# Dense products of an encoder block in two row tiles of 64 partitions instead of one of 128

## The chip, the cores and the metric

The kernel runs on one core of one Trainium2 chip. The metric is the device time of one execution in microseconds (us); the kernel before takes 2383.43 us, the median of three runs from 2383.26 to 2383.95.

A core has five engines that run beside each other and wait for one another through semaphores: TensorE (PE in the profile, with its weight loads as PEld), VectorE (DVE), ScalarE (ACT), GpSimd (POOL) and SyncE (SP), which here issues most of the DMA transfers. TensorE multiplies a stationary operand, which is loaded first, by a moving operand that streams past it column by column, and adds the result into one of eight accumulators (PSUM banks) of 128 partitions by 512 float32.

## The reference

One layer of a bidirectional encoder on 512 tokens of width 2048, all in float32:

```python
h = _rmsnorm(x, g_mix) * (1 + sc1) + sh1
z = h @ w_in                       # latents, GQA q/k/v, gate_a, gate_b
o_a = _mla_attention(...)          # 8 heads, from the latents
o_b = _gqa_attention(...)          # 8 heads, 2 key/value heads
merged = sigmoid(gate_a) * (o_a @ w_br_a) + sigmoid(gate_b) * (o_b @ w_br_b)
x = x + gt1 * (merged @ w_out)
h2 = _rmsnorm(x, g_ffn) * (1 + sc2) + sh2
x = x + gt2 * _expert_choice_ffn(h2, ...)   # 16 experts, 64 tokens each
return _rmsnorm(x, g_final)
```

The dense products are `h @ w_in` (2048 by 6464), the two branch products (1024 by 2048 each) and `merged @ w_out` (2048 by 2048). The shift, scale and gate vectors (`sh1`, `sc1`, ...) come from a product of the conditioning vector with `w_ada`, which VectorE and TensorE compute beside the rest.

## The kernel before

The dense products are computed in a rounded float type (fp32r) that TensorE takes in one pass. To keep float32's precision each operand is split into a rounded part and a rest, and three products are added: hi x hi, lo x hi, hi x lo. ScalarE rounds a chunk of weights (`hi`, L1043) and VectorE subtracts to get the rest (`lo`, L1367).

A dense block, made by `dense_block`, fills four accumulators, banks 0 to 3, each 128 by 512. It goes over the contraction in chunks of 256 rows (two steps of 128, `kk`); a chunk of weights, 256 by 512, is a 512 KB transfer into a ring of eight stage buffers, and there are two buffers for its rounded parts. In each chunk the banks come one after the other: bank 0 gets its six matmuls (three passes by two steps), then bank 1, bank 2, bank 3. So a chunk has 24 matmuls and the bank that is filled last is bank 3. `weights_stationary` says which operand is loaded into the array; the gate blocks load the weights' columns (L606), the input and output blocks load the tokens (L608), and the branch blocks are as the gate blocks.

The blocks, in order: latents (L667, a routine of its own, `latent_chunk`, which the change leaves), three input blocks of eight chunks, eight gate blocks of eight chunks, then attention, then four branch blocks of two halves with four chunks each, then four output blocks of eight chunks, then routing and the experts. In the second input block each chunk has four small matmuls ahead of it (L704); in output blocks 2 to 4 transposes and routing products (L850, L856) stand between chunks; after a gate block come the matmuls of `later_columns` (L575), between the halves of a branch block `gate_row` (L832).

The order is written out by hand, each engine's program by itself. What orders them at a block are these semaphores: `acc_done` and `chunk_used` tell that a bank is complete (`chunk_used` also that a chunk's rounded weights may be overwritten), `acc_free` that a bank has been emptied. Who empties a bank depends on the block: ScalarE in the input blocks (L1134) and the gate blocks (sigmoid, L1157, with a DMA of the result, L1161), VectorE in the branch blocks (one product in the first half, L1653; product and sum in the second, L1655 and L1657) and the output blocks (product and sum, L1678 and L1680). In each of them the engine rounds the next block's first weight chunk right after bank 0:

```python
for b in range(4):
    wait_bank(dve, G_OUT // 4 + j, b, N_OUT + 8 * j + 8)
    V.tensor_tensor(m_tmp[:, :], bank[b][:, :], gt_row[:, ds(W * j, W)], ALU.mult).then_inc(acc_free, 1)
    ...
    if b == 0 and n_next is not None:
        lo(n_next, 0)
```

After the last output block the routing starts from `x1`, which the last of these sums completes.

Of the kernel before, what the change touches and what calls it, by code (L numbers as in the profile page):

```python
# [27 lines left out]
P = 128  # L28
# [14 lines left out]
NSTAGE, NSPLIT = 8, 2  # L43
# [9 lines left out]
KVW = KVR + ROPE  # L53
HALF = (QR + KVW) // 2
NCOR = 3
SC_USES = 32 // NADA

N_Z, N_GATE = 0, 40
# [50 lines left out]
def encoder_block(nc, x, c, w_ada, b_ada, g_mix, w_in, g_cq, g_ckv, w_uq, w_ukv, g_qn, g_kn,  # L109
# [24 lines left out]
    with ctx:  # L134
# [5 lines left out]
        start = arena_at  # L140
# [6 lines left out]
        def at(region, offset, name, shape, dt=F32):  # L147
            size = 4 * math.prod(shape[1:])
            assert offset + size <= sizes[region], (name, offset, size)
            return nc.alloc_sbuf_tensor_at(name, shape, dt, offset=base[region] + offset)  # L150
# [57 lines left out]
        junk = at("A", 32 * KB, "junk", [P, D])  # L208
        cor_tile = [at("C", 6656 * i, f"cor_tile{i}", [P, 4, HALF]) for i in range(NCOR)]
        cor_rows = at("C", 20 * KB, "cor_rows", [P, 2, HALF])  # L210
# [65 lines left out]
        bank = [ctx.enter_context(nc.psum_tensor(f"bank{i}", [P, W], F32)) for i in range(8)]  # L276

        def sem(name):
            return ctx.enter_context(nc.semaphore(name))
# [1 line left out]

        stage_full = [sem(f"stage_full{i}") for i in range(NSTAGE)]
        hi_ready, lo_ready, chunk_used = sem("hi_ready"), sem("lo_ready"), sem("chunk_used")
        acc_done, acc_free = sem("acc_done"), sem("acc_free")

        consts_in, ident_in, rows_in = sem("consts_in"), sem("ident_in"), sem("rows_in")
        x_in = [sem(f"x_in{t}") for t in range(T)]
# [9 lines left out]
        sc_used, sc_rows_ready, sc_col_done, sh_done = sem("sc_used"), sem("sc_rows_ready"), sem("sc_col_done"), sem("sh_done")  # L297
        cor_full = [sem(f"cor_full{i}") for i in range(NCOR)]
        sh32_ready, cor_used, cor_rows_ready, cor_done, cor_added = (
# [48 lines left out]
        def _(sp):  # L348
# [78 lines left out]
            for c8 in range(8):  # L427
                load_gqa(24 + c8)
                half, u = c8 // 4, c8 % 4
                if c8 < NCOR:  # L430
                    sp.wait_ge(hT_lo_ready, 2 * KD)
                else:
                    sp.wait_ge(cor_used, c8 - NCOR + 1)
                sp.dma_start(cor_tile[c8 % NCOR][:, :, :], w_in_v[:, 4 * u:4 * u + 4, HALF * half:HALF * (half + 1)])\
                    .then_inc(cor_full[c8 % NCOR], 16)

# [119 lines left out]
        def _(pe):  # L556
            mm = nc.tensor.matmul
# [6 lines left out]
            for j in range(ROWS):  # L564
                last = nc.tensor.transpose(bank[5][:, 160 + 3 * KG * j:160 + 3 * KG * (j + 1)], ffn_rows[:, :, j], ident[0:3 * KG, 0:3 * KG])
# [18 lines left out]
            def dense_block(n0, g0, chunks, k0, act_hi, act_lo, weights_stationary, ready=None, ready_from=0, before=None, free_from=None):  # L584


                for cc in range(chunks):
                    if before is not None:
                        before(cc)
                    if ready is not None:  # L590
                        pe.wait_ge(ready, ready_from + 2 * cc + 2)
                    pe.wait_ge(hi_ready, n0 + cc + 1)
                    s = (k0 // 2 + cc) % NSPLIT
                    for b in range(4):
                        if cc == 0:
                            pe.wait_ge(acc_free, (g0 if free_from is None else free_from) + b + 1)
                        passes = [(act_hi, w_hi), (act_lo, w_hi), (act_hi, w_lo)]
                        for i, (a, w) in enumerate(passes):
                            if b == 0 and i == 2:
                                pe.wait_ge(lo_ready, n0 + cc + 1 + NSTAGE)  # L600
                            for kk in range(2):
                                first = cc == 0 and i == 0 and kk == 0
                                end = cc == chunks - 1 and i == 2 and kk == 1
                                k = 2 * cc + kk + k0
                                if weights_stationary:
                                    last = mm(bank[b][:, :], w[:, s, kk, b * P:(b + 1) * P], a[:, k, :], start=first, stop=end)  # L606
                                else:
                                    last = mm(bank[b][:, :], a[:, k, b * P:(b + 1) * P], w[:, s, kk, :], start=first, stop=end)  # L608
                        if b == 3:
                            last.then_inc(chunk_used, 1)  # L610
                        elif cc == chunks - 1:
                            last.then_inc(acc_done, 1)


            for t in range(T):
                pe.wait_ge(xn_ready, t + 1)
                for i in range(4):
                    if t:
                        pe.wait_ge((xT_act, xT_dve)[i // 2], 2 * (t - 1) + i % 2 + 1)
                    for kk in range(4):  # L620
                        k = 4 * i + kk
                        last = nc.tensor.transpose(bank[i][:, kk * P:(kk + 1) * P], x_sb[:, t, k * P:(k + 1) * P], ident[:, :])
# [85 lines left out]
            def correction_rows(cc):  # L708
                if cc == 0:
                    pe.wait_ge(cor_rows_ready, 2)  # L710
                    for half, b in ((0, 6), (1, 4)):
                        mm(bank[b][:, 0:HALF], ones[:, :], cor_rows[:, half, :], start=True, stop=True).then_inc(cor_done, 1)

            dense_block(N_Z + 16, G_Z + 8, 8, 0, hT_hi, hT_lo, False, ready=hT_lo_ready, ready_from=KD, before=shift_ahead, free_from=G_Z + 4)
            dense_block(N_Z + 24, G_Z + 12, 8, 0, hT_hi, hT_lo, False, before=correction)
            dense_block(N_Z + 32, G_Z + 16, 8, 0, hT_hi, hT_lo, False, before=correction_rows)
            later_columns(ADA_FIRST)
            dense_block(N_GATE, G_GATE, 8, 0, hT_hi, hT_lo, True)
# [10 lines left out]
            for i in range(7):  # L729
                if i >= 4:  # L730
                    pe.wait_ge(pro_ready, i - 3)
                for t in range(T):
                    src = kr2[:, t, :] if i == 6 else zc[:, t, i * P:(i + 1) * P]
                    last = nc.tensor.transpose(bank[4 + i % 4][:, t * P:(t + 1) * P], src, ident[:, :])
# [74 lines left out]
            with pe.Fori(0, 2) as n:  # L809
                for g in range(4):  # L810
                    H = 4 * n + g + HM
                    if g == 0:
                        pe.wait_ge(ks_ready, n + 1)
                        pe.wait_ge(o_lo, H + 1)
                        for t in range(T):
                            last = nc.tensor.transpose(bank[4][:, t * P:(t + 1) * P], k_stage[:, t, :], ident[:, :])
# [53 lines left out]
            for k in range(KD):  # L870
                last = mm(bank[7][0:NE, 0:1], w_rt[:, k, :], modcol[:, 48 + k:49 + k], start=k == 0, stop=k == KD - 1)
# [13 lines left out]
            for t in range(T):  # L885
                last = nc.tensor.transpose(bank[7][:, t * NE:(t + 1) * NE], work[:, 0, t * P:(t + 1) * P], ident[0:NE, 0:NE])
            last.then_inc(lg_done, 1)
            pe.wait_ge(aff_ready, 1)
            for t in range(T):
                last = nc.tensor.transpose(bank[4][0:NE, t * P:(t + 1) * P], aff[:, t, 0:NE], ident[:, :])  # L890
# [6 lines left out]
            for t in range(T):  # L897
                last = nc.tensor.transpose(bank[5][:, t * NE:(t + 1) * NE], slotT[:, t * P:(t + 1) * P], ident[0:NE, 0:NE])
# [455 lines left out]
        def _(dve):  # L1354
# [72 lines left out]
            def ada_step(k, r):  # L1427

                m = KD * (r - ADA_FIRST) + k
                dve.wait_ge(ada_full[k % NADA], 16 * (SC_USES + 4 * (r - ADA_FIRST) + k // NADA + 1))  # L1430
                if k == 0:
# [521 lines left out]
```

## Time and profile before

| | |
|---|---|
| median of three runs | 2383.43 us |
| profiled execution, span from first to last instruction | 2385.8 us |
| TensorE busy, matmuls | 2188.0 us, 92% |
| TensorE weight loads | 1361.5 us, 57% |
| VectorE busy | 849.1 us, 36% |
| ScalarE busy | 531.7 us, 22% |
| TensorE's mean granted clock | 0.977 of full speed |

The profile is of one execution. Busy shares are means over the whole span; which engine holds up the others in a stage is seen in the chain that ended last, and in the rows of that stage. Matmuls are pipelined: the recorded length of one (some 390 ns in the dense blocks) is longer than the distance between the starts of two, and it is that distance which counts when they follow each other. A row of the timeline merges like instructions that touch, `x2` being two of them.

### The profile page before, as it was taken

What the parts mean: (1) busy time and instruction counts of PE and PEld (TensorE: products, weight loads), DVE (VectorE), ACT (ScalarE), POOL (GpSimd) and SP (SyncE); (2) the same over time, 40 slices, a digit from 0 to 9 for tenths busy, and PEclk for the clock granted to TensorE, in tenths of its full rate; (3) what the DMA queues carried; (4) which work ended last, traced back from release to release, by engine and by line L of the source; (5) the groups of instructions that cost most, each with busy time, mean ns of one, the idle gap of its engine ahead of it and who ended that gap; (6) DMA issues with size and microseconds to landing.
All of it is one profiled execution on the core that took longest, in us unless ns stands there. A gap on an engine that the chain in (4) does not pass through costs nothing.

```text
span 2385.8 us, 27009 instructions
## 1 busy us (share of the span) xinstructions
PE 2188.0 (92%) x10146; PEld 1361.5 (57%) x10146; DVE 849.1 (36%) x1107; ACT 531.7 (22%) x949; POOL 116.0 (5%) x89
## 2 busy tenths in 40 slices
PE   5989899899999998999999969999898989898985
PEld 3777677688874444588887744444444444444432
DVE  3472463866652335444533340111111111111114
ACT  3244242122223335411322221000000000000002
POOL 0000018700000001000000000000000000000000
PEclk9999999999999999999999979999999999999998
DMA  6975495688871100243432259999999999999996
GB/s 248 333 256 180 164 306 163 221 290 320 308 240 40 26 14 0 71 144 120 169 115 87 73 214 415 421 421 422 422 422 422 422 422 422 422 422 422 422 417 243
DMA packets 166844, 635.91 MB, mean 267 GB/s; under 512 B 23118, under 2 KB 35708, under 8 KB 118012
## 3 DMA queue, kind: packets, MB, share of 16 engines
q1 hardware_dynamic: 161692, 625.60, 67.7%
q10 hardware_dynamic: 4608, 8.39, 0.9%
q0 software_dynamic: 480, 1.05, 0.4%
q8 instruction: 43, 0.70, 0.1%
q14 instruction: 21, 0.17, 0.0%
HBM read 622.40 MB, written 12.58 MB: 266 GB/s over the span
## 4 chain that ended last, share of the span: by engine, by line
PE 71%; DMA 19%; DVE 5%; issue 2%; ACT 2%; SPq 1%; DVEq 0%; ACTq 0%
PE bank L606 20%; DMA e_slot<-in_w_e_up 13%; PE bank L608 11%; PE bank L932 9%; PE bank L943 8%; PE bank L906 5%; PE bank L775 3%; PE bank L667 3%; DMA e_slot<-in_w_e_down 2%; DMA stage<-in_w_in 1%; PE bank L822 1%; PE bank L742 1%; PE bank L765 1%; DVE ada_acc L1436 1%; PE bank L762 1%
## 5 line engine op out<-in xcount | busy, mean ns | idle before, releaser
L932 PE MATMUL bank<-e_slot,xgT 128*64 128x512 f32 x2048 | 459.1, 596 | 61.9 <-DMA e_slot<-in_w_e_up 48.7
L932 PEld LDWEIGHTS bank<-e_slot,xgT 128*64 128x64 f32 x2048 | 151.2, 137 | 346.0 <-issue 342.9
L1367 DVE TENSOR_TENSOR w_lo<-stage,w_hi 128x1024 fp32r<-128x1024 f32 (+1 forms) x168 | 214.8, 1278 | 369.8 <-ACT w_hi L1043 369.0
L1043 ACT ACTIVATE w_hi<-stage 128x1024 fp32r<-128x1024 f32 (+1 forms) x168 | 175.2, 1044 | 663.9 <-PE bank L606 371.3
L943 PE MATMUL bank<-e_slot,heT 128*64 128x512 f32 x896 | 196.9, 595 | 0.0
L1436 DVE SCALAR_TENSOR_TENSOR ada_acc<-ada_tile,siluc,ada_acc 128x1024 f32<-128x1024 f32 x120 | 168.2, 1402 | 15.2 <-DMA ada_tile<-in_w_ada 11.7
L606 PE MATMUL bank<-hT_hi,w_lo 128*128 128x512 f32 x512 | 160.6, 395 | 9.8 <-DVE w_lo L1367 9.8
L606 PE MATMUL bank<-hT_hi,w_hi 128*128 128x512 f32 x512 | 160.8, 396 | 0.0
L606 PE MATMUL bank<-hT_lo,w_hi 128*128 128x512 f32 x512 | 159.6, 393 | 0.0
L1296 ACT ACTIVATE xgT<-bank,modcol,a 128x128 f32<-128x128 f32 x128 | 48.1, 456 | 449.4 <-PE bank L906 449.4
L1782 DVE TENSOR_TENSOR x<-x,bank 128x512 f32<-128x512 f32 x128 | 79.5, 683 | 178.4 <-PE bank L917 178.3
L1771 DVE SCALAR_TENSOR_TENSOR y<-bank,val,gt_row 128x512 f32<-128x512 f32 x32 | 21.9, 745 | 323.0 <-PE bank L943 296.7
L906 PEld LDWEIGHTS bank<-sel,xn 128*128 128x128 f32 x1024 | 119.2, 195 | 20.0 <-issue 18.7
L943 PEld LDWEIGHTS bank<-e_slot,heT 128*64 128x64 f32 x896 | 62.3, 137 | 118.6 <-issue 116.1
L906 PE MATMUL bank<-sel,xn 128*128 128x128 f32 x1024 | 124.3, 281 | 1.2 <-DVE sel L1764 1.2
L606 PEld LDWEIGHTS bank<-hT_hi,w_lo 128*128 128x128 f32 x512 | 97.3, 191 | 31.6 <-DVE w_lo L1367 11.5
L606 PEld LDWEIGHTS bank<-hT_lo,w_hi 128*128 128x128 f32 x512 | 97.6, 191 | 20.7
L606 PEld LDWEIGHTS bank<-hT_hi,w_hi 128*128 128x128 f32 x512 | 97.3, 191 | 20.1
L1812 DVE TENSOR_TENSOR sg<-bank,sg 128x512 f32<-128x512 f32 x16 | 10.3, 686 | 210.0 <-PE bank L932 210.0
L606 PE MATMUL bank<-oT_hi,w_hi 128*128 128x512 f32 x256 | 80.6, 396 | 1.7 <-DVE oT_lo L1580 1.7
L608 PE MATMUL bank<-w_hi,mT_hi 128*128 128x512 f32 x256 | 81.1, 398 | 0.0
L608 PE MATMUL bank<-w_hi,mT_lo 128*128 128x512 f32 x256 | 79.1, 390 | 0.0
(268 smaller groups left out, 2671.8 us busy)
## 6 DMA issues: line engine op xcount, KB each, us to landing
e_slot<-in_w_e_gate SPq DMA_DIRECT2D x128, 1024.0 KB, 20.4
e_slot<-in_w_e_up SPq DMA_DIRECT2D x128, 1024.0 KB, 22.8
e_slot<-in_w_e_down SPq DMA_DIRECT2D x128, 1024.0 KB, 23.5
ada_tile<-in_w_ada SPq DMA_DIRECT2D x160, 512.0 KB, 5.4
stage<-in_w_in SPq DMA_DIRECT2D x96, 512.0 KB, 6.6
sh_tile<-in_w_ada SPq DMA_DIRECT2D x32, 512.0 KB, 7.2
stage<-in_w_out SPq DMA_DIRECT2D x32, 512.0 KB, 3.6
sig_gates<-sig ACTq DMA_DIRECT2D x32, 256.0 KB, 2.5
```

The costliest lines, as they stand in the source:

```text
L606: last = mm(bank[b][:, :], w[:, s, kk, b * P:(b + 1) * P], a[:, k, :], start=first, stop=end)
L608: last = mm(bank[b][:, :], a[:, k, b * P:(b + 1) * P], w[:, s, kk, :], start=first, stop=end)
L667: last = mm(acc, a[:, 2 * cc + kk, b * P:(b + 1) * P], w[:, s, kk, w0:w1], start=first, stop=end)
L775: mm(bank[4][:, :], v_sb[:, b, kt, :], pT[:, kt % 2, :], start=kt == 0, stop=kt == 3).then_inc(pv_done, 1)
L906: last = mm(bank[b][:, i * P:(i + 1) * P], xn[:, t, (4 * u + i) * P:(4 * u + i + 1) * P], sel[:, t, :, :], start=t == 0, stop=t == T - 1)
L932: last = mm(bank[b0 + h][64 * e:64 * e + 64, :], xgT[:, k, e, :], e_slot[(c + e) % NSLOT][:, j, h * W:(h + 1) * W], start=k == 0, stop=k = ...
L943: last = mm(bank[h][64 * e:64 * e + 64, :], heT[:, k, 64 * e:64 * e + 64], e_slot[(c + e) % NSLOT][:, 2 * j + h // 2, h % 2 * W:(h % 2 + 1 ...
L1043: A(w_hi[:, c % NSPLIT, :, 0:width], stage[:, c % NSTAGE, :, 0:width], ACT.Copy).then_inc(hi_ready, 1)
L1296: last = A(xgT[:, k, :, :], bank[b][:, i * P:(i + 1) * P].rearrange("p (e c) -> p e c", e=2), ACT.Identity, scale=a1[:, k:k + 1], bias=mod ...
L1367: V.tensor_tensor(w_lo[:, c % NSPLIT, :, 0:width], stage[:, c % NSTAGE, :, 0:width], w_hi[:, c % NSPLIT, :, 0:width].bitcast(F32), ALU.sub ...
L1436: V.scalar_tensor_tensor(ada_acc[:, :], ada_tile[:, k % NADA, :], siluc[:, k:k + 1], ada_acc[:, :], ALU.mult, ALU.add).then_inc(ada_done, 1)
L1782: V.tensor_tensor(x1[:, t, jd * W:(jd + 1) * W], x1[:, t, jd * W:(jd + 1) * W], bank[4 + t][:, :], ALU.add).then_inc(scat_added, 1)
```

## The change

Within a chunk of a dense block the four phases are no longer "bank 0, 1, 2, 3". Each step of 128 rows is used as two halves of 64 partitions. A phase takes a pair of banks; the lower half of the stationary operand feeds one bank while the upper half feeds the other. Phases one and two go over banks (1, 0) and (3, 2); phases three and four swap, so that each bank gets its other half. Each phase has 12 matmuls of 64 rows, 6 for each bank, so a chunk has 48 instead of 24.

A new semaphore, `tiles_done`, lets a phase begin only when the phase two before it, which writes the same two banks through the other halves, is complete. The wait for a free accumulator moves: the first phase of a block waits for banks 0 and 1, the second for banks 2 and 3. The completion of banks 0 and 1 is told at the end of the third phase of the last chunk, that of 2 and 3 at the end of the fourth.

```diff
+ROW_PAIRS = ((1, 0), (3, 2), (0, 1), (2, 3))
...
-                    for b in range(4):
-                        if cc == 0:
-                            pe.wait_ge(acc_free, (g0 if free_from is None else free_from) + b + 1)
+                    tiles = 3 * (n0 - N_Z - 16 + cc)
+                    for phase, pair in enumerate(ROW_PAIRS):
+                        if cc == 0 and phase < 2:
+                            for b in sorted(pair):
+                                pe.wait_ge(acc_free, (g0 if free_from is None else free_from) + b + 1)
+                        if phase >= 2:
+                            pe.wait_ge(tiles_done, tiles + phase - 1)
+                        elif phase == 1:
+                            pe.wait_ge(chunk_used, n0 + cc + NSPLIT)
+                        elif cc > 0:
+                            pe.wait_ge(tiles_done, tiles)
                         passes = [(act_hi, w_hi), (act_lo, w_hi), (act_hi, w_lo)]
...
-                                    last = mm(bank[b][:, :], w[:, s, kk, b * P:(b + 1) * P], a[:, k, :], start=first, stop=end)
...
+                                for half, b in enumerate(pair):
+                                    rows = slice(64 * half, 64 * half + 64)
+                                    if weights_stationary:
+                                        last = mm(bank[b][:, :], w[rows, s, kk, b * P:(b + 1) * P], a[rows, k, :], start=first, stop=end)
+                                    else:
+                                        last = mm(bank[b][:, :], a[rows, k, b * P:(b + 1) * P], w[rows, s, kk, :], start=first, stop=end)
+                                    if end and b < 3:
+                                        last.then_inc(acc_done, 1)
...
-                        if b == 3:
+                        if phase == 3:
                             last.then_inc(chunk_used, 1)
-                        elif cc == chunks - 1:
-                            last.then_inc(acc_done, 1)
+                        elif phase < 2 or cc < chunks - 1:
+                            last.then_inc(tiles_done, 1)
```

The first place is TensorE's program at the end of a branch block's first half and the start of its second. `oT_hi` and `oT_lo` are the attention's output, `w_hi` and `w_lo` the rounded weights and their rest, `diag0` the gate row's operand; before:

```order
L606 MATMUL bank3<-oT_hi_74,w_lo_51 128x512 x2
L831 REGISTER_ALU
L832 MATMUL bank5<-diag0_152,ones_159 128x512 [waits diag_ready]
L592 REGISTER_ALU
L596 REGISTER_ALU [waits hi_ready]
L606 MATMUL bank0<-oT_hi_74,w_hi_50 128x512 [waits acc_free]
L606 MATMUL bank0<-oT_hi_74,w_hi_50 128x512
L606 MATMUL bank0<-oT_lo_75,w_hi_50 128x512 x2
L600 REGISTER_ALU
L606 MATMUL bank0<-oT_hi_74,w_lo_51 128x512 [waits lo_ready]
```

The same place of the changed program:

```order
L617 MATMUL bank2<-oT_hi_74,w_lo_51 128x512
L617 MATMUL bank3<-oT_hi_74,w_lo_51 128x512
L846 REGISTER_ALU
L847 MATMUL bank5<-diag0_152,ones_159 128x512 [waits diag_ready]
L599 REGISTER_ALU [waits hi_ready]
L599 REGISTER_ALU [waits acc_free]
L617 MATMUL bank1<-oT_hi_74,w_hi_50 128x512 [waits acc_free]
L617 MATMUL bank0<-oT_hi_74,w_hi_50 128x512
```

Where one bank was waited for ahead of the first matmul, two are now, and the block before ends with banks 2 and 3 in turn.

The second place is the start of the second phase, shortly behind; before, bank 2's turn (bank 1's stands ahead of it in the same form):

```order
L606 MATMUL bank1<-oT_hi_74,w_lo_51 128x512 x2
L596 REGISTER_ALU
L606 MATMUL bank2<-oT_hi_74,w_hi_50 128x512 [waits acc_free]
L606 MATMUL bank2<-oT_hi_74,w_hi_50 128x512
L606 MATMUL bank2<-oT_lo_75,w_hi_50 128x512 x2
L606 MATMUL bank2<-oT_hi_74,w_lo_51 128x512 x2
L596 REGISTER_ALU
L606 MATMUL bank3<-oT_hi_74,w_hi_50 128x512 [waits acc_free]
```

And in the changed program:

```order
L617 MATMUL bank1<-oT_hi_74,w_lo_51 128x512
L617 MATMUL bank0<-oT_hi_74,w_lo_51 128x512
L599 REGISTER_ALU
L599 REGISTER_ALU [waits acc_free]
L603 REGISTER_ALU [waits acc_free]
L617 MATMUL bank3<-oT_hi_74,w_hi_50 128x512 [waits chunk_used]
L617 MATMUL bank2<-oT_hi_74,w_hi_50 128x512
```

Banks 2 and 3 are waited for together, after the first pair's 12 matmuls, where bank 3 was waited for after 18 full ones.

## Rows read from the trace of the kernel before

**Rows 1.** The page: busy time, and the chain that ended last.

```profile
PE 2188.0 (92%) x10146; PEld 1361.5 (57%) x10146; DVE 849.1 (36%) x1107; ACT 531.7 (22%) x949; POOL 116.0 (5%) x89
...
PE 71%; DMA 19%; DVE 5%; issue 2%; ACT 2%; SPq 1%; DVEq 0%; ACTq 0%
PE bank L606 20%; DMA e_slot<-in_w_e_up 13%; PE bank L608 11%; PE bank L932 9%; PE bank L943 8%; PE bank L906 5%; PE bank L775 3%; PE bank L667 3%; DMA e_slot<-in_w_e_down 2%; DMA stage<-in_w_in 1%; PE bank L822 1%; PE bank L742 1%; PE bank L765 1%; DVE ada_acc L1436 1%; PE bank L762 1%
```

**Rows 2.** Groups by line: the gate blocks' first pass; count, busy, mean ns.

```profile
L606 PE MATMUL bank<-hT_hi,w_hi 128*128 128x512 f32 x512 | 160.8, 396 | 0.0
```

**Rows 3.** Timeline, TensorE, a gate block's chunk: start, length (us), line, operands, count.

```profile
640.19 0.62 PE L606 MATMUL bank<-hT_hi,w_hi 128*128 128x512 f32 x2
...
645.63 0.39 PE L606 MATMUL bank<-hT_hi,w_hi 128*128 128x512 f32 x1
```

**Rows 4.** Timeline, TensorE: the same type with 320 columns, and plain float32.

```profile
55.49 0.45 PE L667 MATMUL bank<-w_hi,hT_hi 128*128 128x320 f32 x2
...
56.95 0.46 PE L667 MATMUL bank<-w_lo,hT_hi 128*128 128x320 f32 x2
...
718.08 3.60 PE L746 MATMUL bank<-cqT,wq 128*128 128x512 f32 x8
```

**Rows 5.** Timeline, expert stage: half-width matmuls in pairs, and their loads.

```profile
1623.97 4.46 PE L943 MATMUL bank<-e_slot,heT 128*64 128x512 f32 x20
...
1624.83 0.14 PEld L943 LDWEIGHTS bank<-e_slot,heT 128*64 128x64 f32 x2 [0.28 <-issue]
```

**Rows 6.** Timeline, weight loads that follow each other closely.

```profile
59.65 0.53 PEld L667 LDWEIGHTS bank<-w_hi,hT_lo 128*128 128x128 f32 x4
...
1269.39 0.29 PEld L875 LDWEIGHTS bank<-ident,shiftT 16*128 16x128 f32 x2 [0.35 <-issue]
```

**Rows 7.** Timeline, end of a branch block on VectorE, and TensorE's gate row.

```profile
1037.23 0.69 DVE L1655 TENSOR_TENSOR m_tmp<-bank,sg_in 128x512 f32<-128x512 f32 x1 [3.88 <-PE bank L606]
...
1038.77 1.23 DVE L1367 TENSOR_TENSOR w_lo<-stage,w_hi 128x1024 fp32r<-128x1024 f32 x1
...
1042.98 0.69 DVE L1655 TENSOR_TENSOR m_tmp<-bank,sg_in 128x512 f32<-128x512 f32 x1
...
1018.44 1.02 PE L832 MATMUL bank<-diag,ones 128*128 128x512 f32 x2
```

**Rows 8.** Timeline, end of a gate block on ScalarE and on TensorE.

```profile
561.86 0.60 ACT L1157 ACTIVATE sig<-bank 128x512 f32<-128x512 f32 x1 [5.83 <-PE bank L606]
...
563.30 0.59 ACT L1157 ACTIVATE sig<-bank 128x512 f32<-128x512 f32 x1
564.06 0.34 ACTq L1161 DMA_DIRECT2D sig_gates<-sig  x1
...
565.66 1.93 PE L575 MATMUL bank<-ones,ada_acc 128*128 128x1 f32 x16
567.45 0.71 PE L606 MATMUL bank<-hT_hi,w_hi 128*128 128x512 f32 x2
```

**Rows 9.** Timeline, output blocks: behind the first, and the end of the last.

```profile
1218.00 0.95 PE L871 MATMUL bank<-modcol,w_rt 128*16 128x1 f32 x32
...
1366.57 0.69 DVE L1678 TENSOR_TENSOR m_tmp<-bank,gt_row 128x512 f32<-128x512 f32 x1 [6.87 <-PE bank L608]
...
1371.65 0.69 DVE L1680 TENSOR_TENSOR x<-x,m_tmp 128x512 f32<-128x512 f32 x1
...
1370.00 0.61 PE L608 MATMUL bank<-w_lo,mT_hi 128*128 128x512 f32 x2
1372.40 2.99 PE L850 MATMUL bank<-ident,x 128*128 128x128 f32 x12 [1.79 <-DVE x L1680]
```

**Rows 10.** Stretches: length, busy time by engine, granted clock, DMA share, GB/s.

```profile
1372.80:1376.10 3.30, 3.25 (x12) 1.86 (x12) 1.50 (x2) 0.30 (x2) 2.44 (x3) 0.50 0.99 417
1400.00:1405.00 5.00, 0.60 (x4) 0.49 (x4) 4.15 (x11) 0.00 (x0) 0.00 (x0) 0.50 0.00 0
```

**Rows 11.** Waits: TensorE over the span; 270 to 312 us; 414 to 462 us.

```profile
PE bank L575 <- DVE sh_acc L1422: 8.7, 1, 8.7
...
ACT w_hi L1043 <- DMA stage<-in_w_in: 32.2, 6, 11.9
...
PEld bank L606 <- DVE w_lo L1367: 11.5, 4, 4.6
```

More of the change, by code:

```diff
@@ L283, in encoder_block @@
         hi_ready, lo_ready, chunk_used = sem("hi_ready"), sem("lo_ready"), sem("chunk_used")
-        acc_done, acc_free = sem("acc_done"), sem("acc_free")
+        acc_done, acc_free, tiles_done = sem("acc_done"), sem("acc_free"), sem("tiles_done")
         consts_in, ident_in, rows_in = sem("consts_in"), sem("ident_in"), sem("rows_in")
@@ L597, in dense_block @@
                         passes = [(act_hi, w_hi), (act_lo, w_hi), (act_hi, w_lo)]
                         for i, (a, w) in enumerate(passes):
-                            if b == 0 and i == 2:
+                            if phase == 0 and i == 2:
                                 pe.wait_ge(lo_ready, n0 + cc + 1 + NSTAGE)
                             for kk in range(2):
-                                first = cc == 0 and i == 0 and kk == 0
-                                end = cc == chunks - 1 and i == 2 and kk == 1
+                                first = cc == 0 and phase < 2 and i == 0 and kk == 0
+                                end = cc == chunks - 1 and phase >= 2 and i == 2 and kk == 1
@@ L604, in dense_block @@
                                 k = 2 * cc + kk + k0
-                                if weights_stationary:
-                                    last = mm(bank[b][:, :], w[:, s, kk, b * P:(b + 1) * P], a[:, k, :], start=first, stop=end)
-                                else:
-                                    last = mm(bank[b][:, :], a[:, k, b * P:(b + 1) * P], w[:, s, kk, :], start=first, stop=end)
-                        if b == 3:
+                                for half, b in enumerate(pair):
[6 more added lines that the diff above has]
+                                        last.then_inc(acc_done, 1)
@@ L610, in dense_block @@
+                                if phase == 2 and cc == chunks - 1 and i == 2 and kk == 0:
+                                    last.then_inc(tiles_done, 1)
+                        if phase == 3:
                             last.then_inc(chunk_used, 1)
-                        elif cc == chunks - 1:
-                            last.then_inc(acc_done, 1)
+                        elif phase < 2 or cc < chunks - 1:
+                            last.then_inc(tiles_done, 1)
             for t in range(T):
```

## The prediction

> **What bounds the kernel now.** I read the page's busy shares and the chain that ended last first [rows 1]: TensorE is 92% busy and carries 71% of the chain, and the two dense lines, L606 and L608, are 31% of it. The reader is to see that this is a chain through the matmuls of the dense products; most of DMA's 19% belongs to the expert stage at the end, which the change does not touch. Then the groups [rows 2]: the eight gate blocks have 512 matmuls for each of three passes, so 192 a block. There are 19 blocks (3 of the input projection, 8 gate, 4 branch, counting both halves, 4 output), hence 3648 dense matmuls. Then one chunk on the timeline [rows 3]: 24 matmuls start between 640.19 and 645.63 us, 226.7 ns each, with no hole. 3648 x 226.7 ns = 827 us, 35% of the span.
>
> What is in the 226.7 ns? Ten matmuls of the same type with 320 columns take 146 ns each, from 55.49 to 56.95 [rows 4]. The difference, 80.7 ns for 192 columns, is 0.42 ns a column, one clock at 2.4 GHz. So 512 columns stream in 213.3 ns and 13.4 ns are left over at each matmul, whatever its length. A plain float32 instruction goes over 512 columns in two clocks each, 426.7 ns, and takes (3.60 - 0.59)/7 = 430 ns [rows 4]: 3 ns left over. The 13.4 ns are the only thing in the stream that two accumulators at once could hide: the column work stays, since each of the two half arrays still streams 512 columns and must do twice as many products.
>
> **The pairs.** Each full matmul becomes two of 64 rows. If a pair runs at once and costs what one did, nothing changes; the ends are 213.3 ns (nothing left over) and 453.4 ns (no overlap, two times 226.7). No instruction of before uses half the rows. The nearest row is the expert stage, whose matmuls use half the columns, two in flight [rows 5]: 20 of them, ten pairs, in 4.46 us, (4.46 - 0.59)/9 = 430 ns a pair, exactly what one full float32 instruction takes, and the two loads of a pair lie within 0.14 us, the length of one. So two tiles do run side by side, and the pair costs what the single cost, leftover included. I take that: a pair costs 226.7 ns.
>
> **Weight loads.** The change doubles them: two of 128 columns per pair. Loads that follow each other closely start some 113 ns apart [rows 6], four in 0.53 us with the last of them 0.19 long, and one with only 16 rows in it costs as much (two in 0.29 us, so 0.10 us apart). So half-height loads are not cheaper: two per pair are some 223 ns if they go one after the other, just under 226.7. The Trainium skill says the same in "TensorE: Matmul & The Clock Gate", LDWEIGHTS: the time goes by columns and a load of 32 rows takes as long as one of 128; by its figure (columns over 1.2 GHz, 107 ns) a pair's loads would be 213 ns, an estimate, and hidden too. They are therefore free, but their cover is only 4 ns thick: if a load costs more in half-height form, the pair grows by twice that.
>
> **Waits inside a block.** A phase waits for the phase two before it, which ended six pairs (1.36 us) earlier; the same holds across chunks. A matmul's end is 0.39 us after its start [rows 3], so these waits are over a microsecond before they are looked at. Cost 0; if a look costs a bubble, 4 per chunk x 152 chunks x some 0.1 us = up to 60 us, which I hold unlikely as today's chunks wait twice without one [rows 3].
>
> **The ends of blocks.** Here the change costs. Today bank 0 is finished 18 matmuls (4.08 us) before the block's last one, and emptied while banks 1 to 3 are still filled; the next block begins at once. Afterwards banks 0 and 1 end together, six pairs before the end, and banks 2 and 3 at the end; and the next block needs 0 and 1 free before its first phase, 2 and 3 before its second. Call E the start of the block's last matmul. Emptying starts 0.43 us after the bank's last matmul has started (in the last output block bank 0's last start is 1370.22 - 4.08 = 1366.14, the first operation on it 1366.57 [rows 9]), so at E - 1.36 + 0.43 = E - 0.93.
>
> Second half of a branch block and output block: VectorE does two operations a bank and rounds a weight chunk after the first [rows 7]: first start 1037.23, the product that frees bank 3 ends 1042.98 + 0.69, 6.44 us in all, all back to back. So bank 3 is free at E + 5.51. Undisturbed, the second phase would start at E + 0.23 + 1.36 = E + 1.59. Loss 3.9 us; four branch blocks, 15.7. Output blocks: the first has 0.9 us of matmuls in between, L871 [rows 9], loss 2.9; the second 0.3 us, L875 [rows 6], loss 3.5; the third 3.9. Sum 10.3. Behind TensorE's wait stand all its later matmuls; ScalarE's rounding waits for the chunk they use, VectorE's for ScalarE, SP's stage load for VectorE, so the hole is passed on whole.
>
> First half of a branch block: one product a bank and one rounding with the durations of the second [rows 7]: 0.69 + 1.23 + 3 x 0.69 + 0.2 of gaps = 4.2 us, bank 3 free at E + 3.3. The row of gate products takes 0.86 us there, L832 [rows 7], so the phase would start at E + 2.45. Loss 0.9, four times, 3.4.
>
> Gate block: ScalarE's first sigmoid, a rounding of 1.05 and the second start 1.44 us apart, then each sigmoid with its DMA issue takes 1.2 [rows 8], from 563.30 to the issue's end at 564.40 and 0.1 more. Fourth ends 1.44 + 2.4 + 0.6 = 4.45 after the first starts, at E + 3.5. The 16 column matmuls (1.8 us) push the next block to E + 2.0 and its second phase to E + 3.4. Loss 0.2, five times, 1.0. The earlier gate and input blocks don't count: there TensorE already waits for others (below).
>
> Tail: after the last output block the routing waits for x1. VectorE's eight operations take 1366.57 to 1372.34, 5.77 us [rows 9]; they end at E + 2.12 today, and at E - 0.93 + 5.77 = E + 4.84 after: 2.7 us. Nothing hides this, as DMA too stands still from 1400 to 1405 until routing is done [rows 10].
>
> Clock: 2.2 us without a matmul from 1370.2 to 1372.4 [rows 9] are followed by 3.3 us at 1.2 GHz (granted 0.50) [rows 10], where half of the work is lost, 1.65 us. The seven new holes (2.3 us, then 1.6) are of that size: 0 to 12 us, and I take 3. "TensorEngine Tiling (Array Packing)", Key Properties, in the Trainium skill adds that TensorE is drained when the tiling mode changes. The trace has this at full-array neighbours without a change of mode too: two dense matmuls behind L575 start 0.32 us apart instead of 0.23 (0.71 - 0.39) [rows 8]. With some 38 such places 0 to 8 us; I take 0.
>
> Sum: 15.7 + 10.3 + 3.4 + 1.0 + 2.7 + 3 = 36 us on the profiled span of 2385.8, 2422; the span stands 2.4 us above the median of the runs, so 2420 us.
>
> Three stretches give nothing and take nothing, since another engine paces TensorE there [rows 11]: the first block of the input projection (8.7 us waiting for the shift columns), its last (ScalarE waits 32.2 us for DMA), the second and third gate block (TensorE waits 11.5 us for VectorE). They hold 72 + 192 + 384 = 648 matmuls; 3000 remain on the path.
>
> **Rivals.**
>
> 1. The other tile hides the exchange, so a pair leaves over only the 3 ns of float32: 10.4 ns saved, 31 us on 3000 matmuls, 38 if the three paced stretches give too. From 2420 that is 2389, and from 2417 (no clock loss) 2379; with all of the 13.4 ns closed (49 us) 2368. This is the way to a faster kernel: its place is the leftover in the pair, and it decides from a pair of some 216 ns down. For it: float32 shows a leftover of only 3. Against it: the column tiles hid none of theirs [rows 5].
> 2. Each half pays its own 13.4 ns: 240.1 ns a pair, 40 us more on 3000, 2460. For it: the loads double and their cover is thin. Against it: two column tiles add nothing to the single's time [rows 5]. "TensorE: Matmul & The Clock Gate", Part 3, in the Trainium skill gives 3.07 times for four row tiles, not 4; by it, as an estimate, two would lose a tenth, some 2490.
> 3. The halves don't overlap: 453 ns a pair, 827 us more, 3250. For it: no row shows row tiles, and type and row tile were never combined here. Against it: rows 5.
>
> **How the numbers follow.** Forecast (226.7 or 223 ns a pair, 2410 to 2428): 0.50; rival 1: 0.24; rival 2: 0.17; rival 3: 0.09. A difference of 0.2% (4.8 us) is about what can be told from no change. Faster: somewhat over half of rival 1, 0.14; same: the rest of it and a little of the forecast, 0.13; slower 0.73. The range leaves out rival 3, the best end of rival 1 and the worst of rival 2: 2377 to 2468; the likeliest case by itself has 2405 to 2432.
>
> **What would show it.** On the timeline, 24 pairs of a chunk in 5.4 us and the two of a pair starting within some 110 ns: right; 5.2 us is rival 1, 5.8 rival 2, 10.9 rival 3. At a branch block's end two holes in TensorE, some 2.3 and 1.6 us, with VectorE's products as releasers; x1's last sum 4.8 us after the last dense matmul. The forecast is wrong if these holes are missing, or if the mean pair is off by more than 3 ns.

## Result and the profile after

The changed kernel takes 2435.76 us (four runs, 2427.64 to 2438.15), the kernel before 2383.48 (four runs): ratio 1.0219, 95% interval 1.0200 to 1.0238. It is slower, as forecast, and the time lies in the range of 2377 to 2468, but above the 2405 to 2432 that the likeliest case had by itself: the loss is 52 us where 36 were forecast. The profiled execution has a span of 2434.7 us, 48.9 more than that of before.

The page after, busy time and chain, against [rows 1]:

```profile
PE 2218.4 (91%) x13794; PEld 1410.4 (58%) x13794; DVE 849.9 (35%) x1107; ACT 530.9 (22%) x949; POOL 116.6 (5%) x89
...
PE 69%; DMA 18%; DVE 7%; issue 3%; ACT 2%; SPq 1%; ACTq 0%; DVEq 0%
PE bank L617 18%; DMA e_slot<-in_w_e_up 13%; PE bank L619 11%; PE bank L947 9%; PE bank L958 8%; PE bank L921 5%; PE bank L682 3%; PE bank L790 3%; DMA e_slot<-in_w_e_down 1%; DVE ada_acc L1451 1%; DMA ada_tile<-in_w_ada 1%; PE bank L837 1%; PE bank L780 1%; PE bank L757 1%; PE bank L761 1%
```

3648 more matmuls (13794 against 10146), yet TensorE is busy only 30 us longer; the share of VectorE in the chain has grown from 5% to 7%. The dense lines are now L617 (gate, branch) and L619 (input, output).

Inside a block nothing has changed. TensorE's timeline in a gate block (columns as in [rows 3]; x4 is two pairs):

```profile
484.44 0.63 PE L617 MATMUL bank<-hT_hi,w_lo 64*128 64x512 f32 x4
...
499.40 0.64 PE L617 MATMUL bank<-hT_hi,w_lo 64*128 64x512 f32 x4
```

The loads on the same timeline, four of them within 0.44 us:

```profile
500.08 0.44 PEld L617 LDWEIGHTS bank<-hT_lo,w_hi 64*128 64x128 f32 x4
```

From 484.44 to 499.40 lie 33 such groups, 66 pairs in 14.96 us: 226.7 ns a pair, the period of one full matmul in [rows 3]. The 96 pairs of a half block without a hole span 21.54 us from the first start to the last, where the same 96 full matmuls took 21.53.

The time is lost at the ends of blocks. The waits of TensorE over the span (us in total, times, longest). The waits for L1670 and L1693 have no counterpart before; the wait for the last sum, L1695, was 1.79 us there [rows 9]:

```profile
PE bank L619 <- DVE m_tmp L1693: 8.7, 6, 2.1
PE bank L617 <- DVE m_tmp L1670: 8.4, 6, 2.1
...
PE bank L865 <- DVE x L1695: 4.7, 1, 4.7
...
PE bank L619 <- DVE m_tmp L1670: 3.3, 2, 2.1
```

Six and two waits for L1670 are the two holes behind each of the four branch blocks, six for L1693 those between the output blocks. One branch end on VectorE's timeline; it answers to [rows 7]:

```profile
1099.52 0.69 DVE L1670 TENSOR_TENSOR m_tmp<-bank,sg_in 128x512 f32<-128x512 f32 x1 [6.59 <-PE bank L617]
1100.25 0.69 DVE L1672 TENSOR_TENSOR mT<-mT,m_tmp 128x512 f32 x1
1101.06 1.22 DVE L1382 TENSOR_TENSOR w_lo<-stage,w_hi 128x1024 fp32r<-128x1024 f32 x1
1102.20 0.68 DVE L1670 TENSOR_TENSOR m_tmp<-bank,sg_in 128x512 f32<-128x512 f32 x1
...
1105.28 0.69 DVE L1670 TENSOR_TENSOR m_tmp<-bank,sg_in 128x512 f32<-128x512 f32 x1
```

TensorE's timeline at the same end, its last pairs and the two holes:

```profile
1100.23 0.61 PE L617 MATMUL bank<-oT_hi,w_lo 64*128 64x512 f32 x4
1102.94 0.72 PE L617 MATMUL bank<-oT_hi,w_hi 64*128 64x512 f32 x4 [2.10 <-DVE m_tmp L1670]
...
1106.10 0.73 PE L617 MATMUL bank<-oT_hi,w_hi 64*128 64x512 f32 x4 [1.50 <-DVE m_tmp L1670]
```

The last pair starts at 1100.46. VectorE begins 0.94 us before it (forecast 0.93) and the product that frees bank 3 ends at 1105.97, 5.51 us behind it (forecast 5.51). The second phase starts at 1106.10.

A gate end on TensorE's timeline; it answers to [rows 8]:

```profile
523.88 0.64 PE L617 MATMUL bank<-hT_hi,w_lo 64*128 64x512 f32 x4
524.45 2.04 PE L576 MATMUL bank<-ones,ada_acc 128*128 128x1 f32 x16
526.42 0.73 PE L617 MATMUL bank<-hT_hi,w_hi 64*128 64x512 f32 x4
...
528.01 1.22 PE L617 MATMUL bank<-hT_hi,w_hi 64*128 64x512 f32 x4
```

Stretches behind two gate ends, in a branch end and behind an output end (columns as in [rows 10]; the granted clock is the third number from the end):

```profile
527.90:531.20 3.30, 3.30 (x18) 2.56 (x18) 1.62 (x2) 1.06 (x1) 0.00 (x0) 0.50 0.34 126
575.70:579.00 3.30, 3.30 (x30) 3.13 (x30) 1.92 (x3) 1.06 (x1) 0.00 (x0) 1.00 0.23 86
1053.55:1056.00 2.45, 2.45 (x12) 1.80 (x12) 2.17 (x4) 0.00 (x0) 0.00 (x0) 0.50 0.00 0
...
1306.10:1313.00 6.90, 5.70 (x28) 4.79 (x28) 3.13 (x4) 0.00 (x0) 0.00 (x0) 0.51 0.37 123
```

Behind the column matmuls the new block runs first at 2.4 GHz, then 3.4 us at 1.2 (0.50): two pairs take 0.85 us instead of 0.45. That happens at four of the five gate ends (480.1, 527.9, 620.0, 667.8 us), not at the one near 574. Before, the clock was never halved there; one gate end of the kernel before, in the same columns:

```profile
518.00:528.00 10.00, 10.00 (x53) 8.61 (x52) 4.57 (x5) 2.94 (x5) 0.00 (x0) 1.00 0.50 174
```

Where the 48.9 us lie, by the starts of the first and last dense matmul of each half block in the two traces:

| place | forecast, us | measured, us |
|---|---|---|
| start to the end of the third gate block | 0 | 1.8 |
| five gate ends | 1.0 | 8.7 |
| attention | 0 | -1.0 |
| four branch first halves | 3.4 | 2.7 |
| four branch second halves | 15.7 | 16.8 |
| three ends between output blocks | 10.3 | 16.1 |
| tail | 2.7 | 3.7 |
| clock, wherever | 3 | (inside the rows above) |

The rows of the start and of attention are no effect of the change that can be told: in the trace of e9 below, which leaves both stages as they were, they read -7.2 and 0.4 by the same count.

### The profile page after: what moved, and what is told of

Read it like the earlier page. It is cut to its first block, busy times and chain, and to the rows that moved or that the text cites. A ratio compares the mean times of both kernels' runs of the same rounds, so it can differ in the third digit from the quotient of the medians.

```text
span 2434.7 us, 34591 instructions
## 1 busy us (share of the span) xinstructions
PE 2218.4 (91%) x13794; PEld 1410.4 (58%) x13794; DVE 849.9 (35%) x1107; ACT 530.9 (22%) x949; POOL 116.6 (5%) x89
## 4 chain that ended last, share of the span: by engine, by line
PE 69%; DMA 18%; DVE 7%; issue 3%; ACT 2%; SPq 1%; ACTq 0%; DVEq 0%
PE bank L617 18%; DMA e_slot<-in_w_e_up 13%; PE bank L619 11%; PE bank L947 9%; PE bank L958 8%; PE bank L921 5%; PE bank L682 3%; PE bank L790 3%; DMA e_slot<-in_w_e_down 1%; DVE ada_acc L1451 1%; DMA ada_tile<-in_w_ada 1%; PE bank L837 1%; PE bank L780 1%; PE bank L757 1%; PE bank L761 1%
## 5 line engine op out<-in xcount | busy, mean ns | idle before, releaser
L617 PE MATMUL bank<-hT_hi,w_lo 64*128 64x512 f32 x1024 | 167.1, 397 | 10.5 <-DVE w_lo L1382 10.5
L1451 DVE SCALAR_TENSOR_TENSOR ada_acc<-ada_tile,siluc,ada_acc 128x1024 f32<-128x1024 f32 x120 | 170.8, 1423 | 16.1 <-DMA ada_tile<-in_w_ada 12.6
L617 PE MATMUL bank<-hT_hi,w_hi 64*128 64x512 f32 x1024 | 168.0, 399 | 1.5 <-ACT sig L1172 1.5
L617 PE MATMUL bank<-hT_lo,w_hi 64*128 64x512 f32 x1024 | 166.0, 395 | 0.0
L617 PEld LDWEIGHTS bank<-hT_hi,w_lo 64*128 64x128 f32 x1024 | 106.1, 190 | 26.7 <-DVE w_lo L1382 13.0
L617 PEld LDWEIGHTS bank<-hT_hi,w_hi 64*128 64x128 f32 x1024 | 105.7, 191 | 16.9 <-issue 2.3
L617 PEld LDWEIGHTS bank<-hT_lo,w_hi 64*128 64x128 f32 x1024 | 106.4, 190 | 14.2
L619 PE MATMUL bank<-w_hi,mT_hi 64*128 64x512 f32 x512 | 83.4, 402 | 12.1 <-DVE m_tmp L1693 8.7
L617 PE MATMUL bank<-oT_hi,w_hi 64*128 64x512 f32 x512 | 83.1, 396 | 11.0 <-DVE m_tmp L1670 8.4
L1827 DVE TENSOR_TENSOR sg<-bank,sg 128x512 f32<-128x512 f32 x16 | 10.3, 686 | 209.9 <-PE bank L947 209.9
L617 PE MATMUL bank<-oT_lo,w_hi 64*128 64x512 f32 x512 | 81.8, 390 | 0.0
```

The source lines that it names most:

```text
L617: last = mm(bank[b][:, :], w[rows, s, kk, b * P:(b + 1) * P], a[rows, k, :], start=first, stop=end)
L619: last = mm(bank[b][:, :], a[rows, k, b * P:(b + 1) * P], w[rows, s, kk, :], start=first, stop=end)
L1451: V.scalar_tensor_tensor(ada_acc[:, :], ada_tile[:, k % NADA, :], siluc[:, k:k + 1], ada_acc[:, :], ALU.mult, ALU.add).then_inc(ada_done, 1)
```

## Experiments

Two theories stood at the start: the loss is the ends of blocks (pairs of banks finish together and are wanted together), or it is the row tiles (loads, a longer pair). The runs of the kernel before that stand beside them took 2380.69 us with e1 to e4, 2380.95 with the others.

**e1, the order alone.** Full 128-row matmuls, but two banks at a time as in the change:

```
-                            for kk in range(2):
...
-                                for half, b in enumerate(pair):
-                                    rows = slice(64 * half, 64 * half + 64)
+                            for b in pair:
...
+                                    last = mm(bank[b][:, :], w[:, s, kk, b * P:(b + 1) * P], a[:, k, :], start=first, stop=end)
```

> Full matmuls of 128 partitions again, but in the changed kernel's order: a phase takes a pair of banks with one step of 128 rows, the next two phases swap nothing but take the other step; so banks 0 and 1 complete 1.36 us before the block's end, as in the changed kernel, and the waits are the same. Theory 'block ends' (a pair costs what one full matmul did, all loss is the holes at the ends of blocks and the clock behind them): 2428 to 2440 us, as the changed kernel, with holes of 2.2 and 1.7 us behind the second half of a branch block and half-clock stretches behind them. Rival 'row tiles' (64-row form, its waits or its lower activity cost the time): 2383 to 2400 us.

2428.02 us, ratio 1.0206 (1.0188 to 1.0223). TensorE at a branch end (timeline):

```profile
1045.05 0.95 PE L616 MATMUL bank<-oT_hi,w_hi 128*128 128x512 f32 x2 [1.88 <-DVE m_tmp L1669]
...
1048.21 0.99 PE L616 MATMUL bank<-oT_hi,w_hi 128*128 128x512 f32 x2 [0.50 <-DVE m_tmp L1669]
```

The same two holes, with no row tile in the kernel; the matmuls between them run at half clock at this end, which shortens the second. The rival falls: the order alone carries most of the loss. By the starts of the dense matmuls, as in the table, e1 loses 1.4 us at the gate ends, 1.7 in the first and 20.7 in the second branch halves, 10.1 between output blocks and 3.2 in the tail: 37 us, where the change loses 48 in these places. Behind two of its branch ends (from 1144.4 and 1195.6 us) the clock stays halved for 6.8 us, beyond the second wait, and these two lose 6.4 and 6.2 us instead of some 4.1. Gate ends have 2.02 us from the last to the next dense matmul, as before, and no halved clock behind them.

**e2, row tiles without the order at the ends.** The first and last chunk of each block full and bank by bank, row tiles in the 106 of 152 chunks between:

```
+                    if cc == 0 or cc == chunks - 1:
...
+                        for b in range(4):
```

> Row tiles in all chunks but a block's first and last, where full matmuls go bank by bank as before; 106 of 152 chunks keep the row tiles. Theory 'block ends': 2383 to 2392 us, nothing lost but some changes of form. Rival 'row tiles': 70% of the 52 us stay, some 2420 us.

2396.11 us, ratio 1.0062 (1.0045 to 1.0079): some 4 us above what was expected. The holes are gone; the rest shows in TensorE's timeline where a block's first chunk ends:

```profile
480.92 0.62 PE L613 MATMUL bank<-hT_lo,w_hi 128*128 128x512 f32 x2
481.37 0.61 PE L613 MATMUL bank<-hT_hi,w_lo 128*128 128x512 f32 x2
481.92 0.73 PE L646 MATMUL bank<-hT_hi,w_hi 64*128 64x512 f32 x4
482.49 0.63 PE L646 MATMUL bank<-hT_lo,w_hi 64*128 64x512 f32 x4
482.95 0.62 PE L646 MATMUL bank<-hT_hi,w_lo 64*128 64x512 f32 x4
```

Groups 0.45 us apart are 0.55 and 0.57 apart around the change of form. A half block with one change takes 21.78 us instead of 21.53: 0.25 us each, 46 changes, up to 11.5 of the 15.4 us. Output blocks two to four, which have full-height transposes and routing products between their row-tiled chunks and so further changes of form, lose 1.4 us each instead of 0.5: 2.7 us more. The last 1.2 are not accounted for.

**e3 and e4, one end each.** Only the last chunk of a block bank by bank (e3, `if cc == chunks - 1`), or only the first (e4, `if cc == 0`), with the code of e2.

> Only the last chunk of a block goes bank by bank with full matmuls; the first chunk still waits for pairs. Theory 'block ends': emptying starts 4 us before the end again, but bank 3 is wanted after 6 pairs and is free 2.8 us after the last matmul's start: a hole of 1.2 us behind each of seven blocks that VectorE empties with two operations, none behind gate blocks or at the tail; 2388 to 2398 us. Rival 'row tiles': 2420 us or more.

> Only the first chunk of a block goes bank by bank; the last ends with pairs, so emptying is late, but each bank is waited for only when its turn comes. Theory 'block ends': a hole of about 0.9 us for bank 1 behind seven blocks and 0.2 to 0.4 us for banks 2 and 3, and the tail's 2.7 us; 2391 to 2402 us. Rival 'row tiles': 2420 us or more.

e3: 2395.13 us, ratio 1.0065 (1.0048 to 1.0081), as expected. Of a branch end's two holes the first is gone, the second, shorter, is left (timeline):

```profile
1035.92 0.73 PE L646 MATMUL bank<-oT_hi,w_hi 64*128 64x512 f32 x4
...
1038.51 0.73 PE L646 MATMUL bank<-oT_hi,w_hi 64*128 64x512 f32 x4 [0.93 <-DVE m_tmp L1699]
```

e4: 2409.46 us, ratio 1.0126 (1.0109 to 1.0143), 7 us above the range expected. The branch ends lose 1.4 to 2.2 us each; what was not expected is the clock behind the gate ends (stretches):

```profile
473.50:476.70 3.20, 3.20 (x9) 2.48 (x8) 0.46 (x2) 1.65 (x2) 0.00 (x0) 0.50 0.76 289
521.20:524.40 3.20, 3.20 (x9) 2.46 (x8) 0.66 (x1) 1.65 (x2) 0.00 (x0) 0.50 0.44 165
569.00:572.20 3.20, 3.20 (x9) 2.48 (x8) 0.99 (x1) 1.57 (x2) 0.00 (x0) 0.50 0.44 164
616.80:620.00 3.20, 3.20 (x9) 2.55 (x8) 0.71 (x1) 1.24 (x2) 0.00 (x0) 0.50 0.42 157
```

Four times 1.65 us are 6.6 of the 7. The stretch from the last to the next dense matmul is 2.22 us there; in e3, with none halved, it is 2.09. So finishing bank by bank saves most, starting bank by bank less, and the clock fell at gate ends where a block ended in row tiles, with the longer stretch behind it.

**e5, twice the loads.** Each half matmul cut in two of 256 columns, each with its own load:

```
+                                for q in range(2):
+                                    cols = slice(256 * q, 256 * q + 256)
```

> The changed kernel with each half matmul cut into two of 256 columns, each with its own weight load: per pair of banks 106.7 ns of columns and two loads of 128 columns. Theory 'loads of the two halves go side by side' (113 ns for both): a pair takes 106.7 + 13.4 = 120 ns, a chunk 5.8 us instead of 5.44, the whole some 2475 to 2500 us. Rival 'loads go one after the other' (the changed kernel's 226.7 ns would then be near a limit of 223 ns by loads): a pair takes 223 ns, a chunk 10.7 us, the whole over 3100 us.

2489.58 us, ratio 1.0440 (1.0401 to 1.0479), as parallel loads wanted. TensorE's timeline (x8 is four pairs):

```profile
330.77 0.64 PE L620 MATMUL bank<-hT_hi,w_lo 64*128 64x256 f32 x8
...
333.16 0.64 PE L620 MATMUL bank<-hT_lo,w_hi 64*128 64x256 f32 x8
```

The loads on the same timeline:

```profile
330.65 0.55 PEld L620 LDWEIGHTS bank<-hT_hi,w_lo 64*128 64x128 f32 x8
331.12 0.55 PEld L620 LDWEIGHTS bank<-hT_hi,w_hi 64*128 64x128 f32 x8
```

Twenty pairs from 330.77 to 333.16: 120 ns each, 106.7 for the columns and again 13.3 left over. Eight loads begin every 0.475 us, 59 ns each, a pace that the matmuls set; loads of the full array follow at some 113 [rows 6], so those of the two halves go side by side. Taken record by record, the two loads of a pair start within 4 ns of each other and last 0.18 us each.

**e7, why the clock falls at gate ends.** The kernel before, with one more column product (two instructions) behind each gate block, so that the stretch without dense work grows from 2.02 to 2.26 us, nearly the 2.29 of the change:

```
+                last = mm(bank[7][:, 8:9], piece, ones[:, 0:1], start=True, stop=True)
```

> The kernel before with one column product more behind each gate block (18 instead of 16 of the one-column matmuls, the last repeated into an unused column), so that the stretch without dense matmuls behind a gate block is 2.25 us as in the changed kernel (2.29) and not 2.02. Rival 'length of the stretch': half-clock stretches appear behind gate blocks three to six as in the changed kernel, 1.65 us each: 2385 to 2393 us. Theory 'the row-tiled chunk ahead of the stretch': no half-clock there, 1 to 2 us for the added matmuls: 2381 to 2385 us.

2387.53 us, ratio 1.0022 (1.0007 to 1.0037). TensorE's timeline at one gate end:

```profile
473.20 0.62 PE L607 MATMUL bank<-hT_hi,w_lo 128*128 128x512 f32 x2
473.66 1.93 PE L575 MATMUL bank<-ones,ada_acc 128*128 128x1 f32 x16
475.45 0.38 PE L576 MATMUL bank<-ones,ada_acc 128*128 128x1 f32 x2
475.69 0.71 PE L607 MATMUL bank<-hT_hi,w_hi 128*128 128x512 f32 x2
```

The stretches behind three gate ends:

```profile
476.70:479.90 3.20, 3.20 (x9) 2.52 (x8) 3.05 (x3) 0.00 (x0) 0.00 (x0) 0.50 0.58 190
524.50:527.70 3.20, 3.20 (x9) 2.52 (x8) 2.47 (x3) 0.00 (x0) 0.00 (x0) 0.50 0.24 42
572.30:575.50 3.20, 3.20 (x16) 2.65 (x15) 1.94 (x2) 0.00 (x0) 0.00 (x0) 1.00 0.36 83
```

Without a row tile the clock is halved from 476.6, 524.4 and 616.6 us on, which costs 1.6 us each, and not at the other two ends, near 572 and 664. The theory that row-tiled chunks ahead of the columns are needed falls: the longer stretch of one-column matmuls is enough, and 0.27 us of switching between the forms is what makes it longer in the change. The other traces fit: e1 to e3, with 2.02 to 2.09 us, have no halved clock behind a gate end, e4, with 2.22, has four. Why one or two of five equal ends keep the full clock is not shown.

**e8 and e9, VectorE's part of the holes.** The sum that follows each bank's product (L1672, L1695) on one column only, in the change (e8) and in the kernel before (e9, L1657 and L1680 there); the other 511 columns of these sums are left out. The line of the branch blocks:

```
+                            V.tensor_tensor(m_b[:, :, 0:1], m_b[:, :, 0:1], m_tmp[:, 0:1].unsqueeze(1), ALU.add).then_inc(mT_ready, 1)
```

> The changed kernel with the second operation per bank (the sum) of the second branch halves and of the output blocks done on one column instead of 512, which leaves out the rest of these sums. Theory 'VectorE's emptying sets the holes': bank 3 is free 1.8 us earlier at seven ends, so the holes there go from 3.9 to about 2.1 us, and the tail is 2.4 us shorter: 13 to 17 us less than the changed kernel, 2413 to 2424 us. Rival 'the waits for two banks and the row tiles' (fixed prices): less than 4 us less.

> The same shortened sums (the rest left out) in the kernel before, as the control. Theory: no hole there to shrink, only the tail behind the last output block, 2 to 3 us less than before. Rival: if the sums held the kernel before up at the seven ends too, 10 us or more less.

e8: 2417.05 us, ratio 1.0139 (1.0107 to 1.0170); e9: 2379.10, ratio 0.9985 (0.9970 to 1.0001), no sure gain. By the ratios some 19 us go with the sums in the change, and not 4 in the kernel before. A branch end of e8 on TensorE's timeline:

```profile
1049.79 0.74 PE L617 MATMUL bank<-oT_hi,w_hi 64*128 64x512 f32 x4 [1.56 <-DVE m_tmp L1670]
...
1051.88 0.73 PE L617 MATMUL bank<-oT_hi,w_hi 64*128 64x512 f32 x4 [0.42 <-DVE m_tmp L1670]
```

VectorE's timeline there, a sum and the next product:

```profile
1049.77 0.16 DVE L1672 TENSOR_TENSOR mT<-mT,m_tmp 128x1 f32 x1
1050.05 0.69 DVE L1670 TENSOR_TENSOR m_tmp<-bank,sg_in 128x512 f32<-128x512 f32 x1
```

With 0.16 instead of 0.69 us a sum, the holes shrink from 2.10 and 1.50 to 1.56 and 0.42. Their length is VectorE's work on four banks that now falls due at once.

## Why the prediction came out as it did

**The pairs** were right to the tenth of a nanosecond: 226.7 ns, and the 13.4 ns left over stay per pair, at 512 columns and (e5) at 256. Rivals 1, 2 and 3 fall with that. The Trainium skill's "TensorE: Matmul & The Clock Gate", Part 3, gives 3.07 times for four row tiles of 32 rows, by which, as an estimate, a pair would lose time; these two halves of 64 rows lose none.

**The loads** were free, as forecast, but for another reason in part: the cover was called 4 ns thin, since the two loads of a pair were taken to go one after the other. They go side by side, and about half of the pair's time was to spare (e5).

**Waits inside a block** cost nothing, as forecast (21.54 against 21.53 us).

**Branch ends** (15.7 and 3.4 forecast, 16.8 and 2.7 measured) were right in mechanism and nearly in size. VectorE's start and its release of bank 3 came within 0.01 us of the forecast at the end shown. The clock is also halved behind the holes at two of the four, and that costs little there: the two ends with it lose 4.3 (the slow stretch 1053.55 to 1056.00) and 4.4 us in all, the two at full clock 4.2 and 3.9. The slow first phase runs while bank 3 is still being emptied, and the wait only gets shorter.

**Gate ends** are the term that was most mis-sized: 1.0 forecast, 8.7 measured. The part worked out was right (0.2 an end for the sigmoids, 0.27 measured, 1.35 in five; e1, with this order and no row tiles, loses 1.4 there). Two were missing. The change of form between row-tiled matmuls and the 16 column products, taken at 0, costs 0.27 an end, 1.35 in five: this is the step "0 to 8 us; I take 0". The trace had shown a gap at full-array neighbours, and I let that stand for the new one. (The 8 doesn't follow from the row either: 38 places at its 0.09 us are 3.4.) The Trainium skill's "TensorEngine Tiling (Array Packing)", Key Properties, says that changing the tiling mode drains TensorE; by e2's 0.25 us a change the trace agrees. And the 0.27 us cost more than themselves: with them in the stretch the clock is halved behind four of the five ends, 1.35 to 1.8 us each, 6 in all. The forecast looked for clock loss only at the seven new holes, not at a stretch that only grew longer.

**Output ends** were 10.3 forecast, 16.1 measured. One of the three is followed by the halved clock from 1306.1 to 1313.0. TensorE between the second and third output block:

```profile
1304.59 0.72 PE L619 MATMUL bank<-w_hi,mT_hi 64*128 64x512 f32 x4 [1.77 <-DVE m_tmp L1693]
...
1307.45 1.22 PE L619 MATMUL bank<-w_hi,mT_hi 64*128 64x512 f32 x4 [1.20 <-DVE m_tmp L1693]
...
1311.85 1.08 PE L619 MATMUL bank<-w_lo,mT_hi 64*128 64x512 f32 x4
```

Here the slow stretch lies behind the second wait, where nothing covers it: 26 half matmuls, about 2.6 us. In e1, with the same order and no row tiles, the three ends lose 10.1 us, as forecast. The routing's full-height matmuls between and inside these blocks add changes of form, some 0.9 us a block as in e2, 2.7 in three; about 0.7 us is left over.

**Tail**: 2.7 forecast, 3.7 measured. The last dense pair starts at 1415.36. VectorE's last sum on its timeline, against [rows 9]:

```profile
1419.65 0.69 DVE L1695 TENSOR_TENSOR x<-x,m_tmp 128x512 f32<-128x512 f32 x1
```

TensorE's next matmul, on its timeline:

```profile
1420.40 3.15 PE L865 MATMUL bank<-ident,x 128*128 128x128 f32 x12 [4.66 <-DVE x L1695]
```

The sum ends 4.98 us behind that pair (forecast 4.84); the wait is 4.66 us where [rows 9] had 1.79.

**Clock**: 3 forecast, some 9 measured, 6 of it at gate ends, 2.6 at one output end, the rest at branch ends. The spread goes with it: the four runs of the changed kernel lie in the order of their mean granted clock, from 0.976 (2427.64 us) to 0.969 (2438.15). That the clock alone makes the spread is not shown.

So the mechanism of the forecast is shown by e1 to e4 and e8, and its shortfall of 13 us by span is the clock (some 6), changes of form (some 4) and remainders. Against the forecast time, 2420, 3 us more are missing: it put the span 2.4 us above the median, and after the change it stands 1 below. The traces of e1 and of the change differ most where the form changes, at gate ends (1.4 against 8.7 us) and between output blocks (10.1 against 16.1); that their medians, 2428 and 2436, differ is not sure, as the intervals overlap. That the time lies in the range is in part luck: the range was as wide as rivals 1 and 2 made it, and both fell, while the likeliest case's own 2405 to 2432 was passed. No variant was surely faster than the kernel before.

## What to carry to other kernels

Two half-height tiles that run at once do the work of one full-height matmul in the same time, so splitting a full contraction gained nothing here; what counted is that its accumulators then finish together. When a change alters which accumulators finish when, work out the emptying engine's queue from the last matmul on, against the moment the next block wants each of them. Look at stretches of light TensorE work that only grow a little, too: here 0.27 us more cost some 1.5 us of clock at most ends, whereas a halved clock inside a wait cost little.

## What the runs showed that was not expected

- Loads of two row halves go side by side: 59 ns each or less, instead of some 113 (e5).
- Changing between full-height and half-height dense matmuls costs 0.25 us each time (e2); there and back around the 16 column products it is 0.27 together.
- One-column matmuls stand as busy TensorE time in the profile, yet the clock fell to half behind 2.26 us of them at three gate ends (e7), and at none of the same ends behind 2.02 us in the kernel before.
